# A hybrid decoder block: the order of all engines' work up to the first down projection written call by call

### Which function is being tuned?

```python
def reference(x, norm_mix_g, w_in, conv_a_w, conv_a_b, ln_a_g, ln_a_b, pool_w, pool_scale,
              w_out, norm_ffn_g, w_up, conv_f_w, conv_f_b, w_down, norm_final_g):
    h = _rmsnorm(x, norm_mix_g[0])                              # x: 1 x 1024 x 1024
    a_val, a_gate, b_in = jnp.split(h @ w_in[0], [512, 1024], axis=-1)
    g = _causal_dwconv(a_val * sigmoid(a_gate), conv_a_w[0], conv_a_b[0])   # 31 taps
    ya = silu(_layernorm(g, ln_a_g[0], ln_a_b[0]))
    # four groups of 128 channels: trailing mean over 2, 4, 8, 16 tokens minus the token,
    # a 128x128 map per group, a scale per channel
    yb = _multiscale_pool_mixer(b_in, pool_w[0], pool_scale[0])
    x = x + concatenate([ya, yb], -1) @ w_out[0]                # 1024 x 1024
    gate, val = jnp.split(_rmsnorm(x, norm_ffn_g[0]) @ w_up[0], 2, axis=-1)  # 2816 each
    gate = _causal_dwconv(gate, conv_f_w[0], conv_f_b[0])       # 3 taps
    x = x + (silu(gate) * val) @ w_down[0]
    return _rmsnorm(x, norm_final_g)
```

### What does the change do?

What each engine computes is unchanged: the same tiles, the same split of the taps between DVE and ACT with POOL, the same passes. The change rewrites the order of PE, DVE, ACT and POOL from the start to the first down projection (down 0), as a list of single calls for every engine.

- Helpers are cut into single steps with their own waits: one half of a weight unit, one quarter of an output tile, one product, one add, one window doubling, one LayerNorm block, one factor or low part.
- POOL's adds of different conv parts are mixed with each other and with the window doublings, ACT's products likewise, in an order given by two tables; the ring's place is counted by `PRODUCTS`. DVE's taps of two parts stand in mixed runs.
- in 11 is done whole ahead of the first half's LayerNorm transposes (before: one half after ln, the other after back). ACT reads the first half of in 10 out early (`tokens_half_made`, `tokens_half_read`), so that in 11 can start in the same slot.
- The quarters of output tiles 0 to 7 alternate between tiles; products of pairs 0, 1 and 2 alternate; one product of pair 2 stands behind down 0's first tile.
- Products on ACT wait only for the add that frees their ring place. A half of a weight unit waits only for the last reader of that half (`last_user`).

```diff
-        PIECES = ([("t1", m) for m in range(TT)] + [("ya", 0, j) for j in range(CT)] + ...
+        HI_PIECES = [
+            ("t1", 0), ("t1", 1), ("t1", 2), ("t1", 3), ("t1", 4), ("t1", 5), ("t1", 6), ("t1", 7),
...
+        PRODUCTS = [
+            (0, 1, 2, 3), (0, 1, 4, 5), (0, 1, 3, 4), (0, 1, 1, 2), (0, 1, 8, 10), (0, 1, 5, 7),
...
+        ADDS = [
+            (0, 1, 1, 16), (1, 0, 1, 3), (0, 1, 16, 18), (1, 0, 3, 4), (1, 1, 1, 2), (1, 0, 4, 5),
...
+            def add(j, h, s):
+
+                n = product_count[j, h, s]
+                if s == 1:
+                    pool.wait_ge(first_tap_done, first_count[j, h])
+                else:
+                    pool.wait_ge(light_step, add_count[j, h, s - 1])
+                pool.wait_ge(product_done, n)
...
-            def unit_hi(q, last_user=None):
-
-                act.wait_ge(raw_loaded[q % 2], raw_loads(q, q % 2))
-                if last_user is not None:
-                    act.wait_ge(pe_done, last_user + 1)
-                for t in range(2):
-                    half_hi(q, t)
...
+            def product(j, h, s):
+
+                n = product_count[j, h, s]
+                act.wait_ge(u_done, j + 1) if (j, h) != (0, 0) else act.wait_ge(u_half_done, 1)
+                if n <= RING:
+                    act.wait_ge(pw_done, 2)
+                else:
+                    act.wait_ge(light_step, add_count[in_order[n - 1 - RING]])
...
-            conv_taps((0, 0, 14))
-            make_u(0, 1)
...
+            make_u(0, 0)
+            taps((0, 0, 4))
+            make_u(0, 1)
+            tap(0, 0)
+            tap(0, 1)
+            taps((0, 0, 3))
+            taps((0, 1, 3), (0, 0, 3))
+            unit_lo(3, 0)
...
+            in_part(10, 1)
+            in_part(11, 0)
+            in_part(11, 1)
+            ln_tokens(0, 0)
+            ln_tokens(0, 1)
+            pool_product(0)
+            ln_back(0, 0)
+            ln_back(0, 1)
+            pool_product(1)
+            out(0, 0)
+            out(1, 0)
+            out(0, 1)
```

More of the change, by code:

```diff
@@ L644, in _ @@
+            low("up", 3, B21)
+            factor(3, T4)
+            low("up", 3, T4)
+            low("up", 3, B22)
+            for i in range(1, LAST - 1):
                 f = 2 * i + 2
@@ L755, in ln_z, with products, ln_std @@
+            def products(j, h, first, end):
+                for s in range(first, end):
+                    product(j, h, s)
+            def ln_std(h):
                 a = h * HT
@@ L981, in _ @@
             silu(0)
[L982 to L985 removed]
+            high(2, T2)
+            high(2, T3)
+            high(2, B21)
+            last_tap(1)
+            high(2, T4)
+            high(2, B22)
+            silu(1)
+            down_high(0, 0)
+            down_high(0, 1)
+            p1_copy(2)
+            gv_high(0)
+            gv_high(1)
+            down_high(0, 2)
+            down_high(0, 3)
@@ new lines, in _ @@
+            tap(0, 1)
+            unit_lo(3, 1)
+            taps((0, 0, 5))
+            join(0, 0)
+            taps((1, 0, 8))
+            unit_lo(4, 0)
+            tap(1, 0)
+            tap(0, 1)
+            taps((1, 0, 6))
+            make_u(2)
+            taps((1, 0, 4))
+            unit_lo(4, 1)
+            tap(1, 0)
+            join(1, 0)
+            tap(2, 0)
+            tap(0, 1)
+            taps((2, 0, 3))
+            unit_lo(5, 0)
+            taps((2, 0, 3))
+            join(0, 1)
@@ new lines, in _ @@
+            taps((2, 0, 4))
+            tap(1, 1)
+            taps((2, 0, 2))
+            unit_lo(5, 1)
+            tap(2, 0)
+            taps((1, 1, 2))
+            tap(2, 0)
+            tap(1, 1)
+            tap(2, 0)
+            make_u(3)
+            taps((2, 0, 3))
+            taps((1, 1, 2))
+            tap(2, 0)
+            tap(1, 1)
+            join(2, 0)
+            taps((3, 0, 3))
+            taps((1, 1, 2), (3, 0, 2))
+            taps((3, 0, 4))
+            tap(1, 1)
@@ new lines, in _ @@
+            tap(3, 0)
+            taps((1, 1, 2))
+            taps((3, 0, 2))
+            unit_lo(6, 0)
+            taps((1, 1, 2))
+            unit_lo(6, 1)
+            taps((3, 0, 2))
+            unit_lo(7, 0)
+            taps((1, 1, 2))
+            unit_lo(7, 1)
+            tap(3, 0)
+            tap(1, 1)
+            tap(3, 0)
+            pool_difference(3)
+            tap(1, 1)
+            taps((3, 0, 4))
+            join(3, 0)
+            tap(3, 1)
+            tap(1, 1)
+            tap(3, 1)
@@ new lines, in _ @@
+            pool_difference(2)
+            diff_lo(0)
+            ln_stat(0, 0)
+            ln_stat(0, 1)
+            ln_stat(0, 2)
+            ln_stat(0, 3)
+            ln_scale(0)
+            taps((1, 1, 2))
+            join(1, 1)
+            tap(2, 1)
+            unit_lo(8, 0)
+            yb_lo(0)
+            pool_difference(1)
+            diff_lo(1)
+            tap(3, 1)
+            ya_lo(0, 0)
+            tap(3, 1)
+            ya_lo(0, 1)
+            ya_lo(0, 2)
+            tap(2, 1)
@@ new lines, in _ @@
+            tap(2, 1)
+            taps((3, 1, 5))
+            tap(2, 1)
+            x1(0)
+            tap(2, 1)
+            taps((3, 1, 2))
+            tap(2, 1)
+            tap(3, 1)
+            norm_apply(FFN, 0, 2)
+            tap(2, 1)
+            x1(1)
+            taps((2, 1, 2))
+            join(3, 1)
+            tap(2, 1)
+            join(2, 1)
+            norm_apply(FFN, 1, 2)
+            t2_lo(0)
+            x1(2)
+            ln_stat(1, 0)
+            ln_stat(1, 1)
+            ln_stat(1, 2)
@@ L1600, in out_units, with out @@
+            units_left = {m: len(OUT_ROWS) for m in range(TT)}
+            LAST_TILE = (6, 6)
+            def out(m, r):
                 n = J_OUT[m]
+                first, last = units_left[m] == len(OUT_ROWS), units_left[m] == 1
+                units_left[m] -= 1
                 if first:
```

1314 lines of the change are left out of this document (807 added, 507 removed), and 31 rows, old and new, of tables (ADDS, HI_PIECES, LO_PIECES, PE_ORDER).

### Where does the old version spend its time?

How to read it: one execution, slowest core, us unless ns; L and a number is a source line. 1 busy time by engine, 2 the same in 40 slices (tenths; PEclk the granted TensorE clock), 3 DMA queues, 4 the chain that set the end, 5 groups by cost and what they waited for, 6 DMA issues and landing times.

```text
span 986.6 us, 10797 instructions
## 1 busy us (share of the span) xinstructions
PE 923.4 (94%) x4106; PEld 761.6 (77%) x4106; DVE 556.2 (56%) x619; ACT 377.5 (38%) x560; POOL 556.0 (56%) x430
## 2 busy tenths in 40 slices
PE   4999995669998999999999999999999999999996
PEld 3888874548886777888888888888888888888885
DVE  5699979947567646254362533625244352533367
ACT  7464573445545343231322414233142322413415
POOL 3369698826026877464665646566464664645620
PEclk9999997879999999999999999999999999999998
DMA  8212011105000101222202222021220202212014
GB/s 291 86 44 86 1 43 43 43 1 149 22 1 22 43 32 54 64 65 64 65 0 64 64 64 64 1 70 60 64 64 27 78 24 65 64 43 64 25 62 171
DMA packets 60197, 58.24 MB, mean 59 GB/s; under 512 B 1609, under 2 KB 53321, under 8 KB 60140
## 3 DMA queue, kind: packets, MB, share of 16 engines
q1 hardware_dynamic: 60144, 57.53, 18.0%
HBM read 53.33 MB, written 4.19 MB: 58 GB/s over the span
## 4 chain that ended last, share of the span: by engine, by line
PE 79%; DVE 11%; POOL 3%; ACT 3%; issue 2%; DMA 1%; SPq 0%; POOLq 0%; DVEq 0%; ACTq 0%
PE slot L1494 77%; DVE slot L1101 4%; POOL conv L538 2%; PE slot L1520 1%; DVE tmp L1058 1%; DVE w_lo L1073 1%; ACT prod L750 1%; DMA x_sb<-in_x 1%; DVE sums L1321 1%; POOL raw L617 0%; ACT tmp L664 0%; POOL sums_f L567 0%; DVE act_lo L1065 0%; DVE tokens L1140 0%; ACT w_hi L679 0%
## 5 line engine op out<-in xcount | busy, mean ns | idle before, releaser
L595 POOL TENSOR_TENSOR ring<-raw,ring 128x512 fp32r<-128x512 f32 x192 | 251.4, 1323 | 238.2 <-ACT ring L858 238.2
L858 ACT ACTIVATE ring<-raw 128x512 fp32r<-128x512 f32 x196 | 116.3, 625 | 384.3 <-POOL raw L617 188.7
L1494 PE MATMUL slot<-act_hi,ring 128*128 128x512 f32 x704 | 226.7, 392 | 5.0 <-DVE raw L1383 3.7
L1494 PE MATMUL slot<-ring,gv_hi 128*128 128x512 f32 x672 | 206.9, 389 | 0.0
L1494 PE MATMUL slot<-sums,ring 128*128 128x512 f32 x792 | 186.8, 389 | 0.3 <-DVE sums L1313 0.3
L1494 PEld LDWEIGHTS slot<-sums,ring 128*128 128x128 f32 x792 | 148.6, 188 | 31.6 <-DVE sums L1313 0.8
L1494 PEld LDWEIGHTS slot<-act_hi,ring 128*128 128x128 f32 x704 | 133.1, 189 | 34.5 <-POOL ring L595 3.6
L1434 DVE TENSOR_TENSOR x_sb<-x_sb,slot 128x1024 f32<-128x1024 f32 x88 | 107.2, 1219 | 78.8 <-PE slot L1494 78.4
L1494 PEld LDWEIGHTS slot<-ring,gv_hi 128*128 128x128 f32 x672 | 126.1, 188 | 26.2
L538 POOL TENSOR_TENSOR conv<-conv,prod 128x512 f32<-128x512 f32 (+10 forms) x82 | 115.4, 1409 | 48.6 <-ACT prod L750 38.3
L1494 PE MATMUL slot<-act_lo,ring 128*128 128x512 f32 x352 | 137.7, 391 | 0.0
(11 more groups left out here) (134 smaller groups left out, 1023.2 us busy)
## 6 DMA issues: line engine op xcount, KB each, us to landing
raw<-in_w_up SPq DMA_DIRECT2D x43, 512.0 KB, 4.5
raw<-in_w_down SPq DMA_DIRECT2D x22, 512.0 KB, 3.3
x_sb<-in_x SPq DMA_DIRECT2D x12, 512.0 KB, 7.0
raw<-in_w_in SPq DMA_DIRECT2D x6, 1024.0 KB, 5.1
raw<-in_w_out SPq DMA_DIRECT2D x4, 1024.0 KB, 4.9
out<-raw SPq DMA_DIRECT2D x8, 512.0 KB, 2.6
gain<-in_norm_mix_g SPq DMA_DIRECT2D x1, 512.0 KB, 5.4
gain<-in_norm_ffn_g SPq DMA_DIRECT2D x1, 512.0 KB, 4.5
```

The source lines that it names most:

```text
L595: nc.gpsimd.tensor_tensor(ring[:, n % RING_W, 1, :], block_raw(n), ring[:, n % RING_W, 0, :].bitcast(F32), ALU.subtract).then_inc(block_lo, 1)
L858: nc.scalar.activation(ring[:, n % RING_W, 0, :], block_raw(n), ACT.Copy).then_inc(block_hi, 1)
L1494: mm = nc.tensor.matmul(out_ap, st[s], mv[v], start=first and s == v == 0, stop=last and s == 1, skip_group_check=onto)
```

### What were the times without the change?

| | |
|---|---|
| time, median of 3 runs | 989.74 us (988.37 to 991.74) |
| the profiled execution's own time | 988.43 us |
| its span, first to last instruction | 986.6 us |
| PE busy in the span | 923.4 us (94%), 4106 matmuls |
| DVE, POOL, ACT busy | 556.2 (56%), 556.0 (56%), 377.5 us (38%) |
| mean granted TensorE clock | 0.98 of full |

### What was expected?

DVE was taken to bound the mixer's first half, engine orders to cost after 188 us, TensorE to pace the rest. Down 0 ending at 372.3 instead of 399.7 saves 27.4 us: 988.4 to 961.0, taken as 962, range 951 to 980.

### What happened to the run time?

The kernel now needs 3.0% less time.

The changed kernel takes 960.13 us (median of 4 runs, 959.27 to 960.44) where the kernel before, run beside it, takes 989.41 (988.37 to 991.74). The ratio is 0.9703, 95% interval 0.9691 to 0.9716. The forecast was 962, range 951 to 980. The profiled execution took 960.01 us with a span of 958.2.

A forecast was written before the change was run, and what follows sets the result against it.

The forecast's parts named there:

- the later losses: TensorE's waits from out 0 to down 0: 3 for sums, 2 half clock, 1 second back, 2.5 hand-offs; total 8.6 us.
- Start: Up to in 0's second half: new order of token tiles costs 1.3 us, between 0 and 3; second half at 41.9.
- Fourth join: DVE's last join before the first ln: queue of taps, weight halves and joins ends at 162.4; TensorE loses 0.7 us.
- 57 x 0.77: DVE's queue before the fourth join: 57 taps following a tap on the same sum, at 0.77 us each.
- ln to out 0: Chain of statistics, normalize, back, silu, ya: 22 us, between 19 and 27, with out 0 at 184.4 instead of 188.0.
- Out 0 to down 0: TensorE from out 0 to down 0's end: 179.3 us of work plus 8.6 lost, ending at 372.3 instead of 399.7.
- Alternation is nearly nothing (1.4 us).: DVE's 158 taps: mixing two sums takes dependent taps from 81 to 68, worth 13 x 0.11 = 1.4 us.
- DVE and POOL bind more than counted: Rival: fourth join 5 to 6 us later and sums' stage keeps its 13.8 lost; 976, say 970 to 984; chance 0.22.
- The second conv half did not starve: Rival: POOL's adds in the second conv half wait on ACT's products, last join near 255, about 995 us; chance 0.07.
- The loop behind: Rival: lead lost at the loop's beginning, where raw buffers for pairs 3 and 4 are reloaded; 987 to 992; chance 0.03.
- The sums did not get dearer beside POOL: Sums' stage: a denser POOL makes DVE's sums with two SBUF inputs dearer (1.514 us before); called the first rival mechanism.
- Full from 190 on: Sign of being right: TensorE's granted clock is full from 190 us on.

The follow-up runs named there:

- The runs with one and three waits: Changed kernel with DVE's fulfilled waits left out, one wait per tap: 955.72 us; kernel before with two waits more ahead of each tap: 995.90 us.
- the two runs with the statistics first: LayerNorm statistics ahead of the second pool difference on DVE: with several order edits on the changed kernel 960.12 us; with idle filled, old start, single waits 957.03 us.
- the run with the taps in runs: Changed kernel with DVE's taps sorted by part between other instructions, so more taps follow one on the same sum: 966.54 us against 960.13.

### Why was the prediction right, and where it was off?

- *The sum.* 27.4 us were forecast for the span, 28.4 measured. The terms were off by 0.6 (start), 3.8 (up to the first ln), -2.4 (to out 0) and -3.1 us (to the end of down 0), and these cancel: that the total came within 1 us is in part luck. Within the working, the parts of the later losses (3, 2, 1 and 2.5) make 8.5, not 8.6, and their upper bound stands once as 20 and once as 16.
- *Start.* 41.9 forecast, 42.50 measured: the first projection matmul at 24.95 (24.7), 1.9 us lost instead of 1.3, and 1.8 shown by the run with the old start.
- *TensorE to in 11.* 119.8 us of work from 42.5 on give 162.3; ACT was released by in 11 at 162.5.
- *DVE's idle.* 8 us forecast, 7.88 measured, in the right place.
- *Fourth join: the step that failed.* Its end was forecast at 162.4 and came at 166.8, so TensorE lost 4.3 us there instead of 0.7. The mis-sized term is "57 x 0.77" for dependent taps: 0.87 measured from start to start, 5.7 us more over 57. The 0.77 was read from the kernel before, whose tap waits once. The change adds two waits to each tap; they were costed at nothing ("none of weight is added") and not named. The runs with one and three waits show the price in both kernels. The other terms held or gave a little back: the ten weight halves took 16.4 us for 17.0, and a tap by turns takes 0.65 from start to start (13.04 less 0.74, over 19 steps) for 0.67.
- *ln to out 0.* 22 forecast, 19.6 measured. No run settles which part was put 2.4 us too dear; the two runs with the statistics first show only that this reordering on DVE does not shorten it.
- *Out 0 to down 0.* 179.3 of work and 8.6 lost forecast; 184.8 in all, 5.5 lost. The second ln started at 231.18 (228 forecast) and the last join ended at 229.2, so the second conv half was, as expected, just covered. The sums cost nothing but the 1.1 us by issue, against 3 allowed: from 303.18 on TensorE has no gap. The first down matmul is at 346.8, forecast 348 to 352.
- *"Alternation is nearly nothing (1.4 us)."* Right for the 13 dependent taps fewer and the price of one wait that it was worked out from; at three waits a dependent tap costs 0.22 more than one by turns, and the 13 are worth 2.9. The 6.4 us of the run with the taps in runs are for 36 dependent taps more, and are no measure of this term.
- *Rivals.* That DVE and POOL bind more than counted held for the fourth join, but by the waits. The second conv half did not starve: POOL waited for ACT's products six times, 4.00 us at most, instead of 13.12 once. The loop behind took nothing back. The sums did not get dearer beside POOL: DVE from 240 to 345 us by form (busy us, mean ns, idle before) has

```profile
L1542 DVE TENSOR_TENSOR act_lo<-act_lo_f,act_hi 128x512 fp32r<-128x512 f32 x4 | 6.5, 1634 | 0.9 <-ACT act_hi L992 0.8
L1550 DVE TENSOR_TENSOR sums<-sums_f,sums 128x512 fp32r<-128x512 f32 x4 | 5.5, 1382 | 0.0
```

The sums took 1514 ns in the earlier trace rows. The low parts in the row above them did get dearer; before they were

```profile
L1305 DVE TENSOR_TENSOR act_lo<-act_lo_f,act_hi 128x512 fp32r<-128x512 f32 x4 | 4.5, 1135 | 0.0
```

- *Clock.* "Full from 190 on": 0.98 to the second ln and 1.00 behind it.

So the mechanism was right (TensorE fed by orders that meet, kept to the end one to one), and its parts are not separable: quarters and products by turns lose 25.3 and 7.7 us if undone, in 11 ahead is worth 0.0 by itself in the old kernel, and the change carried two costs, 1.8 at the start and 4.4 in its waits. The orders of ACT and POOL were not undone by themselves, so what they bring is not shown.

### What carries over to other kernels?

When code that issues instructions one by one is rewritten, read its waits as instructions: a second and third wait that are long fulfilled still cost where an instruction follows its predecessor's result (0.10 us each time here), so say each wait once per engine. Price an operation that the change rewrites by what stands in the new code, not by the old trace alone. And where several engines are written by hand, judge an order against the others': moving in 11 on TensorE alone brought nothing while other engines set the chain, and putting back one part of TensorE's order cost 25.3 of the 29.3 us that all orders together bring.
